# Mixer weight units: rounding on ScalarE, remainders on VectorE at fixed places, none on GpSimd

## The chip, the cores and the metric

The kernel runs on one core of one Trainium2 chip. A core has five engines that run their own instruction streams and meet through semaphores: TensorE (PE in the profile) multiplies matrices and writes to PSUM, VectorE (DVE) and ScalarE (ACT) work on SBUF and PSUM, GpSimd (POOL) works on SBUF, and SyncE (SP) only starts DMA transfers here. The metric is the device time of one execution in microseconds, lower is better.

## The reference, cut to what matters

Two layers. Each projects the 520 tokens (512 of a prompt, 8 samples) with one combined matrix, feeds the columns to three token mixers, joins their outputs with an output matrix, and then runs a mixture of 16 experts:

```python
for l in range(DEPTH):
    proj = jnp.einsum('btd,de->bte', x, w_in[l])
    xa, ga, qb, fb, vb, gb, qc, kc, vc, gc = jnp.split(proj, pts, axis=-1)
    ya, ... = _rglru_mixer(xa, ga, ...)      # recurrence
    yb, ... = _hgrn2_mixer(qb, fb, vb, gb, ...)
    yc, ... = _retention_mixer(qc, kc, vc, gc, ...)
    y_mix = jnp.einsum('bte,ed->btd', jnp.concatenate([ya, yb, yc], axis=-1), w_out[l])
    x = _layernorm(ALPHA * x + y_mix, ln1_g[l], ln1_b[l])
    x = _layernorm(ALPHA * x + _moe(x, ...), ln2_g[l], ln2_b[l])
```

All of it is float32, with a float32 result.

## The kernel before

**Units.** TensorE multiplies float32 in a reduced form (fp32r). To keep precision each weight tile w is split into a rounded part, `high = round(w)`, and a remainder, `low = w - high`, and three products replace one (high x high, high x low, low x high). A weight tile of 128 x 1024 is a unit. A mixer has 36 units a layer: two for each of the 14 parts of the input projection, in the order `xa ga fb qb vb gb kc0 qc0 vc0 gc0 kc1 qc1 vc1 gc1` (part p has units 2p and 2p + 1), and eight for the output matrix, units 28 to 35. SyncE loads a unit into one of six `raw` slots; the split goes to one of four `ws` slots, each with a high and a low half.

**Who splits.** Units 0 to 3 are rounded by ScalarE (`first_highs`) and subtracted by VectorE (`first_lows`). Units 4 to 35 are done by GpSimd in `mixer_parts`: it waits for the raw slot and for `m_used` (TensorE's count of finished units, so that the split slot is free), rounds with a `tensor_scalar` (L473), drains, subtracts with a `tensor_tensor` (L475) and raises `m_low`. TensorE waits for `m_low` before each unit (`unit_low`), SyncE too before it loads the unit that takes the same raw slot, six units later. The experts' units, after the mixer, are rounded by ScalarE and subtracted by VectorE.

**What sets the order.** Each engine's program is written out by hand, and nothing reorders it. TensorE runs the parts in the order above with the mixers' own matmuls between them: after `qb` the recurrence's gates, then `vb`, `gb`, a transpose of the states, seven levels of HGRN2 scores, `kc0`, `qc0`, the HGRN2 output, then for each half j of the retention heads `vc`, `gc`, scores and outputs, with `kc1` and `qc1` in the first half; last the four columns of the output projection. PSUM is used in two halves of four banks (`turn`, `quad_free`), so a projection also waits until the one two turns ahead is evicted. ScalarE evicts every part: `part()` waits on `m_used` for that part. VectorE computes the recurrence's constants (`lamt`, L1403 to L1433), the convolution (L1448, L1450), the recurrence (L1457 to L1487), the levels, the `y` products (L1609), the rotations (L1630) and the scores (L1644, L1646). GpSimd, between its units, also multiplies by the rotations' sines (L499), four times a layer, at the places in `SINE_AFTER`.

Of the kernel before, what the change touches and what calls it, by code (L numbers as in the profile page):

```python
# [7 lines left out]
P = 128  # L8
TOK = SEQ + DEC_BATCH
# [26 lines left out]
SINE_AFTER = [2 * IN_PARTS.index(n) + 1 for n in ("vc0", "vc0", "qc1", "vc1")]  # L36
# [89 lines left out]
def build_program(nc, A, O):  # L126
# [6 lines left out]
    with ctx:  # L133
# [109 lines left out]
        def z(off, *dims):  # L243
# [42 lines left out]
          passes_known m_low m_used w_high v_split g_split e_used  # L286
# [179 lines left out]
        def _(pool):  # L466
            def mixer_parts(l, pairs, k):

                slot = k % RAW_SLOTS
                dst = [mixer_split(k, part) for part in range(2)]  # L470
                pool.wait_ge(mixer_raw_loaded[slot], l * (MIX_UNITS // RAW_SLOTS * 16) + (k // RAW_SLOTS + 1) * 16)
                wait_apart(pool, s["m_used"], l * MIX_UNITS + k - SPLIT_SLOTS + 1)
                nc.gpsimd.tensor_scalar(dst[0], raw[:, slot, :], 1.0, 0.0, ALU.mult, ALU.add)  # L473
                pool.drain()
                nc.gpsimd.tensor_tensor(dst[1], raw[:, slot, :], dst[0].bitcast(f32), ALU.subtract).then_inc(s["m_low"], 1)  # L475

# [10 lines left out]
            for l in range(DEPTH):  # L487
                pool.wait_ge(s["passes_known"], l + 1)
                before = pool.value_load(passes_i[0:1, l:l + 1], min_val=0, max_val=DEPTH * PASSES)
                pairs = pool.snap(before * PAIRS)  # L490
                rot = 0
                for k in range(MIX_UNITS):
                    if k >= FIRST_UNITS:
                        mixer_parts(l, pairs, k)

                    for _ in range(SINE_AFTER.count(k)):
                        pool.wait_ge(s["rot_swapped"], l * 4 + rot + 1)
                        sinb = table("sin").unsqueeze(1).to_broadcast([P, 2, TOK])
                        nc.gpsimd.tensor_tensor(c_swapped[rot % 2], c_swapped[rot % 2], sinb, ALU.mult).then_inc(s["rot_sin"], 1)  # L499
                        rot += 1  # L500
# [419 lines left out]
        def _(act):  # L920
# [14 lines left out]
            for l in range(DEPTH):  # L935
# [24 lines left out]

                def part():

                    b = turn()
                    parts[0] += 1
                    act.wait_ge(s["m_used"], l * MIX_UNITS + 2 * parts[0])
                    return b, ps[:, b:b + 4, 0:HALF]
# [206 lines left out]

                for k in (KC - 2, KC - 1):
                    act.wait_ge(s["y_c"], 4 * l + k - KC + 5)
                    nc.scalar.activation(ysT[:, 0, k, :], y32[:, k, :], ACT.Copy).then_inc(s["y_high"], 1)
# [820 lines left out]
```

## Time and profile before

| | before |
|---|---|
| median of 3 runs | 1702.54 us (1695.67 to 1703.29) |
| profiled execution, time | 1705.9 us |
| its span, first to last instruction | 1704.0 us |
| mean granted TensorE clock in it | 0.852 of full speed |
| busy TensorE / VectorE / ScalarE / GpSimd | 1328.0 / 1044.7 / 746.5 / 323.9 us |
| the span's last chain, by engine | TensorE 46%, VectorE 22%, issue 12%, ScalarE 8%, GpSimd 1% |

The two mixers take about 16 to 430 us and 875 to 1270 us of the span; routing, the experts and the second normalization lie between and behind them. A timeline row gives the start in us, the length in us, the engine, the line of the kernel, the operation, what it writes and reads, how many instructions were merged, and in brackets how long the engine had been idle before it and what ended that. Shares of busy time over the whole span mix stages with different limits, so rows of one stage are read.

### The profile page before, as it was taken

The page shows a single profiled execution, that of the slowest core. Times are in us where ns is not written, and L with a number is a line of the kernel's source. Part 1 is how long each engine was busy: PE and PEld are TensorE (multiplying, and loading weights), DVE is VectorE, ACT ScalarE, POOL GpSimd, SP SyncE. Part 2 cuts the span into 40 slices and gives each one's busy share as a digit, 9 for nine tenths or more (in the row PEclk, how much of TensorE's full clock was granted, in tenths as well). Part 3 has the DMA queues.
Part 4 walks back from the last instruction along what each step waited for, and adds up shares of the span by engine and source line. Part 5 has one row for each costly group of instructions (what it writes and reads, how often), then busy time and mean ns, then how long its engine had stood idle before and what let it go on. Part 6 is the DMA issues. An engine that isn't in the chain of part 4 may idle for free.

```text
span 1704.0 us, 23141 instructions
## 1 busy us (share of the span) xinstructions
PE 1328.0 (78%) x8114; PEld 1158.6 (68%) x8114; DVE 1044.7 (61%) x1268; ACT 746.5 (44%) x804; POOL 323.9 (19%) x190
## 2 busy tenths in 40 slices
PE   7668989979419999999059589898783399999960
PEld 7667879769318777777059588787772387777750
DVE  3487260642538888887653953525425388888857
ACT  2231211210328888887423312121102488888853
POOL 1530152602120000000215313344111200000010
PEclk9885888969759999999569768798896699999995
DMA  7740131323068999998502201222220699999943
GB/s 192 239 136 2 52 112 53 99 61 116 1 223 323 386 375 396 389 393 290 188 19 82 63 25 32 83 87 65 78 99 18 246 374 392 394 397 392 393 162 120
DMA packets 169948, 321.50 MB, mean 189 GB/s; under 512 B 42968, under 2 KB 106128, under 8 KB 169744
## 3 DMA queue, kind: packets, MB, share of 16 engines
q1 hardware_dynamic: 126128, 248.37, 40.2%
q10 hardware_dynamic: 38624, 53.30, 9.0%
q0 software_dynamic: 5120, 18.81, 2.8%
q8 instruction: 48, 0.79, 0.2%
q14 instruction: 28, 0.23, 0.0%
HBM read 278.16 MB, written 42.31 MB: 188 GB/s over the span
## 4 chain that ended last, share of the span: by engine, by line
PE 46%; DVE 22%; issue 12%; ACT 8%; DVEq 4%; DMA 3%; ACTq 2%; SPq 2%; POOL 1%; POOLq 0%
PE ps L582 12%; PE ps L889 8%; PE ps L784 6%; DVE ws L1881 4%; PE ps L866 4%; PE ps L590 3%; ACT ws L1242 2%; DVE ws_more L1881 2%; PE ps L638 2%; PE ps L730 2%; SPq L383 1%; DVE x L1739 1%; DVE x L1737 1%; DMA xd<-x,di 1%; PE ps L848 1%
## 5 line engine op out<-in xcount | busy, mean ns | idle before, releaser
L582 PE MATMUL ps<-xsT,ws 128*128 128x260 f32 x2112 | 273.1, 294 | 23.8 <-ACTq L977 13.9
L582 PEld LDWEIGHTS ps<-xsT,ws 128*128 128x128 f32 x2112 | 270.4, 200 | 26.2 <-ACTq L977 14.1
L866 PE MATMUL ps<-ws,XeT 128*128 128x512 f32 x1152 | 276.3, 396 | 1.5 <-DVE XeT L1887 1.5
L866 PEld LDWEIGHTS ps<-ws,XeT 128*128 128x128 f32 x1152 | 215.4, 189 | 48.0 <-issue 2.3
L475 POOL TENSOR_TENSOR ws<-raw,ws 128x1024 fp32r<-128x1024 f32 x64 | 163.6, 2556 | 11.8 <-issue 2.9
L1881 DVE TENSOR_TENSOR ws<-raw,ws 128x1024 fp32r<-128x1024 f32 x128 | 152.0, 1220 | 19.0 <-ACT ws L1242 18.7
L473 POOL TENSOR_SCALAR ws<-raw 128x1024 fp32r<-128x1024 f32 x64 | 81.6, 1275 | 371.9 <-issue 346.4
L1242 ACT ACTIVATE ws<-raw 128x1024 fp32r<-128x1024 f32 x128 | 129.0, 1055 | 19.2 <-PE ps L889 15.6
L784 PE MATMUL ps<-ws,xsT 128*128 128x256 f32 (+1 forms) x960 | 121.0, 290 | 10.6 <-DVE xsT L1702 10.6
L784 PEld LDWEIGHTS ps<-ws,xsT 128*128 128x128 f32 (+1 forms) x960 | 114.6, 178 | 16.8 <-issue 11.1
L523 POOL DMA_INDIRECT yb<-yd,do x4 | 3.5, 872 | 641.7 <-DMA yd<-yb 641.1
L1881 DVE TENSOR_TENSOR ws<-raw_a,ws 128x1024 fp32r<-128x1024 f32 x96 | 111.9, 1216 | 3.3 <-ACT ws L1242 3.0
L1242 ACT ACTIVATE ws<-raw_a 128x1024 fp32r<-128x1024 f32 x96 | 98.7, 1058 | 13.2 <-PE ps L866 13.2
L889 PE MATMUL ps<-ws,hT 128*128 128x512 f32 x384 | 95.8, 399 | 0.0
L889 PE MATMUL ps<-ws_more,hT 128*128 128x512 f32 x384 | 94.8, 396 | 0.0
L866 PE MATMUL ps<-ws_more,XeT 128*128 128x512 f32 x384 | 94.6, 395 | 0.0
L590 PE MATMUL ps<-ws,xsT 128*128 128x256 f32 (+1 forms) x720 | 87.1, 282 | 4.4 <-DVEq L1623 3.6
L1887 DVE TENSOR_TENSOR XeT<-ps,XeT 128x1024 fp32r<-128x1024 f32 x32 | 39.1, 1220 | 81.7 <-ACT XeT L1255 81.7
L590 PEld LDWEIGHTS ps<-ws,xsT 128*128 128x128 f32 (+1 forms) x720 | 81.6, 169 | 10.1 <-DVEq L1623 4.4
L848 PE MATMUL ps<-tab,Xe 128*128 128x128 f32 x256 | 36.8, 293 | 64.7 <-DMA Xe<-xd 64.7
L889 PEld LDWEIGHTS ps<-ws_more,hT 128*128 128x128 f32 x384 | 72.2, 188 | 17.1
L866 PEld LDWEIGHTS ps<-ws_more,XeT 128*128 128x128 f32 x384 | 72.2, 188 | 16.9
(349 smaller groups left out, 2044.9 us busy)
## 6 DMA issues: line engine op xcount, KB each, us to landing
raw<-in_exp_w_up SPq DMA_DIRECT2D x96, 512.0 KB, 8.5
raw<-in_exp_w_gate SPq DMA_DIRECT2D x64, 512.0 KB, 8.4
raw<-in_w_in SPq DMA_DIRECT2D x56, 512.0 KB, 4.1
raw_b<-in_exp_w_gate SPq DMA_DIRECT2D x48, 512.0 KB, 8.7
raw_a<-in_exp_w_down SPq DMA_DIRECT2D x48, 512.0 KB, 5.1
raw_b<-in_exp_w_down SPq DMA_DIRECT2D x48, 512.0 KB, 7.6
raw_a<-in_exp_w_up SPq DMA_DIRECT2D x32, 512.0 KB, 8.5
raw<-in_exp_w_down SPq DMA_DIRECT2D x32, 512.0 KB, 8.6
```

Source lines behind the costliest of these rows:

```text
L473: nc.gpsimd.tensor_scalar(dst[0], raw[:, slot, :], 1.0, 0.0, ALU.mult, ALU.add)
L475: nc.gpsimd.tensor_tensor(dst[1], raw[:, slot, :], dst[0].bitcast(f32), ALU.subtract).then_inc(s["m_low"], 1)
L582: op = nc.tensor.matmul(ps[:, b + 2 * c + th, 0:HALF], w[a][:, k, c * P:(c + 1) * P], xsT[:, bb, 4 * half + k, th * HALF:(th + 1) * HALF], ...
L590: op = nc.tensor.matmul(ps[0:r, b + t % 4, 256 * (t // 4):256 * (t // 4) + 256], xsT[:, bb, 4 * half + k, t * P:t * P + r], w[a][:, k, :], ...
L638: op = nc.tensor.matmul(ps[:, b + 2 * (h % 2) + t // 2, at:at + w], kk[pr, c, sl], q, start=True, stop=True, skip_group_check=True)
L784: op = nc.tensor.matmul(ps[0:r, b + t % 4, 256 * (t // 4):256 * (t // 4) + 256], ysT[:, bb, 4 * half + k, t * P:t * P + r], w[a][:, k, :], ...
L848: op = nc.tensor.transpose(ps[:, 2 * e + k // 4, (k % 4) * P:(k % 4) * P + SLOTS], rows[:, k, :], ident)
L866: op = nc.tensor.matmul(ps[:, 2 * e + m, :], XeT[:, bb, e, 2 * q + kk, :], w[a][:, kk, :], start=q + kk + i3 == 0, stop=q == 3 and kk == 1 ...
L889: op = nc.tensor.matmul(ps[:, 4 + 2 * e + half, :], hT[:, e, bb, q, :], expert_split(k0, a)[:, half * 512:half * 512 + 512], start=q + i3 ...
L1242: nc.scalar.activation(expert_split(k, 0), expert_raw(k), ACT.Copy).then_inc(s["w_high"], 1)
L1881: TT(expert_split(k, 1), expert_raw(k), expert_split(k, 0).bitcast(f32), ALU.subtract)\
L1887: TT(XeT[:, 1, e].rearrange("p k c -> p (k c)"), ps[:, 2 * e:2 * e + 2, :].rearrange("p b c -> p (b c)"), XeT[:, 0, e].rearrange("p k c -> ...
```

## The change

GpSimd's `mixer_parts` goes, with its place in GpSimd's loop; the four sine multiplications a layer stay, now without units between them. ScalarE gets `mixer_highs(p)`, which rounds the two units of part p, and calls it in `part()` ahead of the eviction of part p - 1 (from the second part on), and for units 30 to 35 behind the last square root. VectorE gets `mixer_lows(p)`, which waits for the roundings (`m_high`) and subtracts, at sixteen written places a layer. The `ws` and `raw` slots, the loads and TensorE's program are unchanged.

```diff
-SINE_AFTER = [2 * IN_PARTS.index(n) + 1 for n in ("vc0", "vc0", "qc1", "vc1")]
...
         @block.gpsimd
-            def mixer_parts(l, pairs, k):
-                slot = k % RAW_SLOTS
-                dst = [mixer_split(k, part) for part in range(2)]
-                pool.wait_ge(mixer_raw_loaded[slot], l * (MIX_UNITS // RAW_SLOTS * 16) + (k // RAW_SLOTS + 1) * 16)
-                wait_apart(pool, s["m_used"], l * MIX_UNITS + k - SPLIT_SLOTS + 1)
-                nc.gpsimd.tensor_scalar(dst[0], raw[:, slot, :], 1.0, 0.0, ALU.mult, ALU.add)
-                pool.drain()
-                nc.gpsimd.tensor_tensor(dst[1], raw[:, slot, :], dst[0].bitcast(f32), ALU.subtract).then_inc(s["m_low"], 1)
...
-                for k in range(MIX_UNITS):
-                    if k >= FIRST_UNITS:
-                        mixer_parts(l, pairs, k)
-                    for _ in range(SINE_AFTER.count(k)):
-                        pool.wait_ge(s["rot_swapped"], l * 4 + rot + 1)
...
+                for rot in range(4):
+                    pool.wait_ge(s["rot_swapped"], l * 4 + rot + 1)
...
         @block.scalar
+                def mixer_highs(p):
+                    for k in (2 * p, 2 * p + 1):
+                        act.wait_ge(mixer_raw_loaded[k % RAW_SLOTS], l * (MIX_UNITS // RAW_SLOTS * 16) + (k // RAW_SLOTS + 1) * 16)
+                        act.wait_ge(s["m_used"], l * MIX_UNITS + k - SPLIT_SLOTS + 1)
+                        nc.scalar.activation(mixer_split(k, 0), raw[:, k % RAW_SLOTS, :], ACT.Identity).then_inc(s["m_high"], 1)
                 def part():
                     b = turn()
                     parts[0] += 1
+                    if parts[0] > 1:
+                        mixer_highs(parts[0])
                     act.wait_ge(s["m_used"], l * MIX_UNITS + 2 * parts[0])
...
+                for p in range(len(IN_PARTS) + 1, len(IN_PARTS) + 2):
+                    mixer_highs(p)
                 for k in (KC - 2, KC - 1):
                     act.wait_ge(s["y_c"], 4 * l + k - KC + 5)
                     nc.scalar.activation(ysT[:, 0, k, :], y32[:, k, :], ACT.Copy).then_inc(s["y_high"], 1)
+                for p in range(len(IN_PARTS) + 2, MIX_UNITS // 2):
+                    mixer_highs(p)
...
         @block.vector
+                def mixer_lows(p):
+                    for k in (2 * p, 2 * p + 1):
+                        dve.wait_ge(s["m_high"], l * (MIX_UNITS - FIRST_UNITS) + k - FIRST_UNITS + 1)
+                        TT(mixer_split(k, 1), raw[:, k % RAW_SLOTS, :], mixer_split(k, 0).bitcast(f32), ALU.subtract)\
+                            .then_inc(s["m_low"], 1)
+                mixer_lows(2)
                 dve.wait_ge(s["xa_sb"], l + 1)
...
                 dve.sem_inc(s["u_ready"], 1)
+                mixer_lows(3)
+                mixer_lows(4)
...
                 dve.sem_inc(s["ratio_ready"], 1)
+                mixer_lows(5)
                 dve.wait_ge(s["k_sig"], l + 1)
...
                 dve.sem_inc(s["clamped"], 1)
+                mixer_lows(6)
...
                 dve.sem_inc(s["p_ready"], 1)
+                mixer_lows(7)
...
                 dve.sem_inc(s["s_ready"], 1)
+                mixer_lows(8)
...
                         dve.sem_inc(s[name], 1)
                     turn()
                     turn()
+                    mixer_lows(9 + 4 * j)
                     dve.wait_ge(s["v_c"], n2)
...
                     dve.sem_inc(s["cvx_ready"], 1)
+                    mixer_lows(10 + 4 * j)
...
                     dve.sem_inc(s["cs_ready"], 1)
+                    if j == 0:
+                        mixer_lows(11)
...
                     dve.sem_inc(s["cd_ready"], 1)
+                    if j == 0:
+                        mixer_lows(12)
...
+                mixer_lows(15)
                 for k in (KC - 2, KC - 1):
                     dve.wait_ge(s["y_high"], l * 5 + k - KC + 6)
...
                     column_stats(cc, 4)
+                    if cc < 2:
+                        mixer_lows(16 + cc)
```

Three places, as the two programs have them in order. The rows give the line, the operation, what is written and read (`mixer` and `y` are the mixers' scratch, `ws` the split, `raw` the loaded unit), the shape and a count. The first is VectorE at the head of a layer, between the last of the constants and the convolution. Before:

```order
L1433 SCALAR_TENSOR_TENSOR c<-lamt 128x2
L1435 MEMSET mixer 128x2x3
L1437 COPY mixer<-csst 128x24 x2
L1448 TENSOR_SCALAR mixer<-mixer,convw,convb 128x512
L1448 TENSOR_SCALAR mixer<-mixer,convw,convb 128x8
```

And now:

```order
L1428 SCALAR_TENSOR_TENSOR c<-lamt 128x2
L1430 MEMSET mixer 128x2x3
L1432 COPY mixer<-csst 128x24 x2
L1441 TENSOR_TENSOR ws<-raw,ws 128x1024 x2
L1451 TENSOR_SCALAR mixer<-mixer,convw,convb 128x512
L1451 TENSOR_SCALAR mixer<-mixer,convw,convb 128x8
```

The remainders of `fb`, units 4 and 5, came in between the constants and the convolution. The second place is VectorE in the recurrence. Before:

```order
L1457 TENSOR_SCALAR mixer<-mixer 128x1040
L1458 TENSOR_TENSOR mixer<-mixer 128x1040
L1460 RECIPROCAL mixer<-mixer 128x1040
L1462 TENSOR_TENSOR mixer<-mixer 128x1040
L1465 TENSOR_SCALAR mixer<-mixer 128x1040
L1470 TENSOR_SCALAR mixer<-mixer,oml,lb 128x520
```

And now:

```order
L1441 TENSOR_TENSOR ws<-raw,ws 128x1024 x4
L1462 TENSOR_SCALAR mixer<-mixer 128x1040
L1463 TENSOR_TENSOR mixer<-mixer 128x1040
L1465 RECIPROCAL mixer<-mixer 128x1040
L1467 TENSOR_TENSOR mixer<-mixer 128x1040
L1470 TENSOR_SCALAR mixer<-mixer 128x1040
L1441 TENSOR_TENSOR ws<-raw,ws 128x1024 x2
L1476 TENSOR_SCALAR mixer<-mixer,oml,lb 128x520
```

Those of `qb` and `vb` stand ahead of it, those of `gb`, units 10 and 11, behind its first five steps. The third place is VectorE from the HGRN2 output to the scores of the first retention half. Before:

```order
L1604 RECIPROCAL mixer<-mixer 128x1040
L1606 SCALAR_TENSOR_TENSOR mixer<-mixer,ng 128x1040
L1609 TENSOR_TENSOR y<-mixer 128x1040
L1630 TENSOR_TENSOR mixer<-mixer 128x1040 x2
L1637 TENSOR_TENSOR mixer<-mixer,tab 8x1024 x2
L1644 TENSOR_TENSOR mixer<-ps,tab 128x1024
L1646 TENSOR_TENSOR mixer<-mixer,tab 128x1024
```

And now:

```order
L1613 RECIPROCAL mixer<-mixer 128x1040
L1615 SCALAR_TENSOR_TENSOR mixer<-mixer,ng 128x1040
L1618 TENSOR_TENSOR y<-mixer 128x1040
L1639 TENSOR_TENSOR mixer<-mixer 128x1040 x2
L1441 TENSOR_TENSOR ws<-raw,ws 128x1024 x2
L1647 TENSOR_TENSOR mixer<-mixer,tab 8x1024 x2
L1441 TENSOR_TENSOR ws<-raw,ws 128x1024 x2
L1655 TENSOR_TENSOR mixer<-ps,tab 128x1024
L1657 TENSOR_TENSOR mixer<-mixer,tab 128x1024
```

The remainders of `gc0`, units 18 and 19, now stand behind the two rotation sums, and those of `kc1` behind the samples' values.

## Rows read from the trace of the kernel before

**Rows 1.** Page, groups: line engine op, tiles, count | busy, mean ns | idle before
```profile
L475 POOL TENSOR_TENSOR ws<-raw,ws 128x1024 fp32r<-128x1024 f32 x64 | 163.6, 2556 | 11.8 <-issue 2.9
L1881 DVE TENSOR_TENSOR ws<-raw,ws 128x1024 fp32r<-128x1024 f32 x128 | 152.0, 1220 | 19.0 <-ACT ws L1242 18.7
L1242 ACT ACTIVATE ws<-raw 128x1024 fp32r<-128x1024 f32 x128 | 129.0, 1055 | 19.2 <-PE ps L889 15.6
```
**Rows 2.** Timeline, TensorE, layer 0: projections `fb`+`qb`, `gb`, state transposes, `gc1`
```profile
56.26 24.78 PE L582 MATMUL ps<-xsT,ws 128*128 128x260 f32 x192 [13.91 <-ACTq L977]
...
99.17 11.61 PE L582 MATMUL ps<-xsT,ws 128*128 128x260 f32 x96
117.77 0.58 PE L618 MATMUL ps<-tab,outst 128*20 128x128 f32 x2 [6.99 <-DVEq L1488]
...
314.70 11.61 PE L582 MATMUL ps<-xsT,ws 128*128 128x260 f32 x96
```
**Rows 3.** Groups of VectorE's instructions in 36 to 55 us (layer 0's constants)
```profile
L1428 DVE TENSOR_SCALAR lamt<-lamt 128x2 f32<-128x2 f32 x8 | 6.9, 863 | 0.6
L1426 DVE TENSOR_TENSOR lamt<-lamt 128x2 f32<-128x2 f32 x8 | 6.2, 780 | 0.6
L1422 DVE TENSOR_SCALAR oml<-lb 128x2 f32<-128x2 f32 x1 | 1.0, 970 | 0.3 <-issue 0.3
```
**Rows 4.** The same groups in 875 to 883.2 us (layer 1's constants)
```profile
L1428 DVE TENSOR_SCALAR lamt<-lamt 128x2 f32<-128x2 f32 x8 | 1.4, 169 | 0.6
L1426 DVE TENSOR_TENSOR lamt<-lamt 128x2 f32<-128x2 f32 x8 | 1.3, 161 | 0.6
```
**Rows 5.** Timeline, TensorE, layer 1: the first four projections
```profile
875.38 47.73 PE L582 MATMUL ps<-xsT,ws 128*128 128x260 f32 x384 [2.40 <-DVEq L1392]
```
**Rows 6.** Timeline, GpSimd, layer 0's head: the remainder of unit 4
```profile
40.29 2.40 POOL L475 TENSOR_TENSOR ws<-raw,ws 128x1024 fp32r<-128x1024 f32 x1 [0.51 <-DMA raw<-in_w_in]
```
**Rows 7.** Timeline, VectorE, the same moment
```profile
40.37 2.34 DVE L1426 TENSOR_TENSOR lamt<-lamt 128x2 f32<-128x2 f32 x1
```
**Rows 8.** Timeline, VectorE, layer 0's recurrence
```profile
90.39 0.70 DVE L1457 TENSOR_SCALAR mixer<-mixer 128x1040 f32<-128x1040 f32 x1 [27.38 <-ACTq L1006]
...
100.35 1.39 DVE L1465 TENSOR_SCALAR mixer<-mixer 128x1040 f32<-128x1040 f32 x1
...
106.94 3.42 DVE L1475 TENSOR_TENSOR mixer<-mixer 128x1040 f32<-128x1040 f32 x1
...
113.50 2.24 DVE L1479 TENSOR_TENSOR mixer<-mixer,h 128x16 f32<-128x16 f32 x1
```
**Rows 9.** Timeline, TensorE: `gc0`, scores, next matmuls, `kc1`; layer 1's next matmuls
```profile
224.04 11.61 PE L582 MATMUL ps<-xsT,ws 128*128 128x260 f32 x96
235.49 1.95 PE L713 MATMUL ps<-mixer 128*128 128x128 f32 x16
...
241.66 7.19 PE L730 MATMUL ps<-mixer 8*128 8x512 f32 x8 [3.14 <-DVEq L1649]
...
265.75 14.29 PE L582 MATMUL ps<-xsT,ws 128*128 128x260 f32 x96
...
1084.57 7.19 PE L730 MATMUL ps<-mixer 8*128 8x512 f32 x8 [3.25 <-DVEq L1649]
```
**Rows 10.** Timeline, VectorE, layer 0: `y` product, rotation sums of both halves
```profile
225.52 1.92 DVE L1609 TENSOR_TENSOR y<-mixer 128x1040 f32<-128x1040 f32 x1
227.56 5.23 DVE L1630 TENSOR_TENSOR mixer<-mixer 128x1040 f32<-128x1040 f32 x2
...
310.72 5.43 DVE L1630 TENSOR_TENSOR mixer<-mixer 128x1040 f32<-128x1040 f32 x2
```
**Rows 11.** Stretches: from:to, length, busy of PE PEld DVE ACT POOL, PEclk, DMA, GB/s
```profile
99.17:110.78 11.61, 11.61 (x98) 11.40 (x96) 11.26 (x9) 4.92 (x5) 8.21 (x4) 1.00 0.48 145
...
240.00:242.00 2.00, 0.34 (x1) 0.34 (x2) 1.39 (x1) 0.30 (x1) 0.31 (x1) 0.68 0.16 37
```
**Rows 12.** Timeline, VectorE, layer 0: the last two `y` remainders
```profile
375.01 3.44 DVE L1702 TENSOR_TENSOR xsT<-y,xsT 128x520 fp32r<-128x520 f32 x2
```

More of the change, by code:

```diff
@@ L285, in build_program @@
         SEMS = """waits_apart ident_loaded kept_sb tables_loaded params_loaded zeroed params_ready small_in small_exp prob_exp lg_shifted x_tile_ready
-          passes_known m_low m_used w_high v_split g_split e_used
+          passes_known m_high m_low m_used w_high v_split g_split e_used
           xT_ps xT_high xT_low
@@ L489, in _ @@
                 before = pool.value_load(passes_i[0:1, l:l + 1], min_val=0, max_val=DEPTH * PASSES)
-                pairs = pool.snap(before * PAIRS)
-                rot = 0
-                for k in range(MIX_UNITS):
-                    if k >= FIRST_UNITS:
-                        mixer_parts(l, pairs, k)
-                    for _ in range(SINE_AFTER.count(k)):
-                        pool.wait_ge(s["rot_swapped"], l * 4 + rot + 1)
-                        sinb = table("sin").unsqueeze(1).to_broadcast([P, 2, TOK])
-                        nc.gpsimd.tensor_tensor(c_swapped[rot % 2], c_swapped[rot % 2], sinb, ALU.mult).then_inc(s["rot_sin"], 1)
-                        rot += 1
+                for rot in range(4):
+                    pool.wait_ge(s["rot_swapped"], l * 4 + rot + 1)
+                    sinb = table("sin").unsqueeze(1).to_broadcast([P, 2, TOK])
+                    nc.gpsimd.tensor_tensor(c_swapped[rot % 2], c_swapped[rot % 2], sinb, ALU.mult).then_inc(s["rot_sin"], 1)
                 xt = x[:, GPSIMD_TILE, :]
```

## The prediction

> **What bounds the kernel now.** I read the times first, then TensorE's timeline for its gaps, then VectorE's and GpSimd's timelines at those gaps. The profiled execution took 1705.9 us, its span 1704.0; the median of the three runs is 1702.54, so a difference found in the trace is added to that median. The change touches only the token mixer of each of the two layers (about 16 to 430 us and 875 to 1270 us), so I read only there. TensorE does the projections part by part in a fixed order, and the reader should look at what ends its gaps. None ends with GpSimd. In layer 0 it stands still 13.91 us before `fb`, until ScalarE has evicted `xa`, and 6.99 us before the state transposes, until VectorE's recurrence is done [rows 2]. After `gc0` it stands still 3.14 us for VectorE's handling of the scores, 3.25 us in layer 1 [rows 9]. So VectorE and its handshakes with ScalarE set the mixer's pace. GpSimd works ahead in its own queue, a mean 2.56 us for a remainder beside its rounding [rows 1], and TensorE never waits for it.
>
> GpSimd does touch the path in another way. The constants' sixteen two-element instructions and the one on `oml` take 6.9 + 6.2 + 1.0 us in layer 0 [rows 3]; the same sixteen take 1.4 + 1.3 in layer 1, where GpSimd is mostly idle at that point [rows 4]. One of them starts at 40.37 and lasts 2.34 us, ending at 42.71; a GpSimd remainder starts at 40.29, lasts 2.40 and ends at 42.69 [rows 6, 7]. VectorE's instruction stood until GpSimd's was over.
>
> **The change part by part.** It removes 64 roundings and 64 remainders from GpSimd, adds 64 roundings of 1.055 us to ScalarE and 64 remainders of 1.22 us to VectorE (both prices from the experts' units, same shape) [rows 1], so some 39 us of VectorE and 34 us of ScalarE a layer. What counts is where each pair stands.
>
> *Head of layer 0 (units 4, 5).* Without GpSimd the constants take what they take in layer 1: 14.1 - (1.4 + 1.3 + 0.16) = 11.2 us less, and the eviction of `xa` moves up by as much. `fb` then waits for one rounding and one remainder behind that eviction: 1.06 + 1.22 + 0.1 of handshakes = 2.4. The second unit follows 1.2 us later, under the first one's matmuls. `fb` starts at 56.26 - 11.2 + 2.4 = 47.4 instead of 56.26, after TensorE's previous end (56.26 - 13.91 = 42.35) [rows 2], so the gain is not cut off: **-8.8**. The convolution behind the remainders has `fb` and `qb` (24.78 us) to hide it. In layer 1 four projections run 47.73 us without a gap [rows 5], which covers both: 0.
>
> *`gb` (units 10, 11), both layers.* Their remainders stand behind the recurrence's tanh part. VectorE starts that at 90.39 and ends it at 100.35 + 1.39; without the lock the last instruction takes 0.70, as the same shape does at 90.39 [rows 8], so unit 10 is ready at 101.1 + 1.25 = 102.4. `gb` started at 99.17 [rows 2]: a new gap of 3.2 us, and `gb` ends at 114.0. VectorE pays 2.4 for the pair but gets back 2.2 (3.42 to 1.22), 2.1 (2.24 to 0.16) and 0.7 [rows 4, 8] or more, so its states come before 115 and TensorE's own end is last. Level 0 also waits for ScalarE's eviction of `gb`, 1.2 us more. It starts at 115.3 against 117.77 + 0.58 = 118.35: 3.05 gained at full clock. In a gap the granted clock can fall from 2.4 to 1.2 GHz: in 240 to 242 us, the end of the 3.14 us gap, its mean was 0.68, while the `gb` of before ran at 1.00 [rows 11]. What a fallen clock costs the next projections: 24.78 for two against 2 x 11.61 [rows 2] is 1.6, and 14.29 for one against 11.61 [rows 9] is 2.7. So the gain is 0.35 to 3.05; the gap is as long as the 3.14 one, hence I take the fall at 1.6: 1.45 a layer, **-2.9**.
>
> *`gc0` (units 18, 19), both layers.* This is the costly place. `vc0` and `gc0` ran back to back, `gc0` from 224.04 to 235.65 [rows 9]. Now unit 18's remainder stands behind VectorE's two rotation sums, and those behind the `y` product. That product starts at 225.52 and lasts 1.92, the two sums 5.23 [rows 10]; unlocked, with 1.22 each and 0.1 between, the sums end at 225.52 + 3 x 1.24 + 0.2 = 229.45 and the remainder at 230.75. ScalarE rounds after the `y` product and two load issues, in time. TensorE gets a gap of 6.75 us, and the clock falls: 1.6 to 2.7 more; I take 1.6, from the row whose gap, like this one, comes straight after projections. Given back: from the end of the scores (235.49 + 1.95 = 237.44) to the next matmuls at 241.66 were 4.2 us [rows 9], because VectorE came late and was locked; unlocked it is two products and handshakes, 2.6. Net 6.75 + 1.6 - 1.6 = 6.8 a layer, with bounds 5.2 (no fall) and 7.9. The next wait, for `co`, only moves along. **+13.6** for both.
>
> *`gc1` (units 26, 27).* The sums of the second half start at 310.72 [rows 10]; 310.72 + 2 x 1.24 + 0.2 + 1.25 = 314.65 against `gc1`'s 314.70 [rows 2]. Free, but with no cover: whatever VectorE loses there, TensorE waits.
>
> *End of the mixer (units 30, 31).* Two remainders, 2.4 us, now stand before the last two `y` remainders. Those took 3.44 us for two half-size ones that unlocked need about 1.3 [rows 12], since GpSimd's remainder of that moment goes. 0 to +0.4 a layer; I set it against like reliefs at the scores of the second half: 0.
>
> *The rest.* Units 6 to 9, 12 to 17, 20 to 25, 28, 29 and 32 to 35 are rounded while ScalarE waits for a projection, and subtracted where VectorE waits for TensorE or ScalarE: 0. If such cover were gone, a pair would cost 2.4. Raw loads now wait for VectorE's remainders, three parts ahead: 0. What SP and GpSimd still do loses waits only.
>
> Sum: -8.8 - 2.9 + 13.6 = +1.9, so 1702.54 + 1.9 = **1704.4**.
>
> **The rivals.** *A, relief everywhere, no new waits.* If VectorE reached units 10 and 18 before TensorE does, the gaps would not come: -8.8, twice -5.0 at the states (the 2.2, 2.1, 0.7; the 2.4 is then hidden), twice -1.6 at the scores, sum -22.0, time 1680.5. It decides at 99.17 and 224.04. Against it speak the fixed order and the long VectorE work ahead (90.39 to 101.74) that no lock stretches. "Perfetto Trace Analysis" of the Trainium skill, section "Optimizing Scalar/DVE Operations", would have it so: since GpSimd and VectorE share a read port, shifting work between those two might not help, so taking it off GpSimd should cost VectorE little. By that rule the time is A's; the trace agrees on the lock (2.34 us beside 2.40) but not on a cost of nothing, since the reader of the result is TensorE.
>
> *B, slower: the clock.* Each of three new waits a layer drops the clock at the dear price of 2.7, and `gc1` waits too. `gb` then gains 0.35, `gc0` costs 7.9, `gc1` 0.8 + 2.7 = 3.5: -8.8 + 2 x (7.9 + 3.5 - 0.35) = +13.3, time 1715.8. It decides at 314.70: a remainder of unit 26 that comes later than that by enough for the clock to fall. For it: cover of 0.05 us only. Against: a wait of under a microsecond.
>
> *C, the change doesn't do what it says at the head.* Layer 0's constants also run beside loads and zero stores, layer 1's don't. If that traffic stretched them, the head gives +2.4 instead of -8.8: sum +13.1, time 1715.6. Against it: the ends at 42.71 and 42.69 [rows 6, 7].
>
> **How the numbers follow.** A measurement of this kernel tells 0.5% (8.5 us) from no change: faster is below 1694.0, slower above 1711.1. Forecast 0.72, A 0.08, B 0.13, C 0.05, and 0.02 for a faster one between the forecast and A. The forecast's own ends: no clock falls, -8.8 - 6.1 + 10.4 = -4.5, or 1698.0; all fall at 2.7, -8.8 - 0.7 + 15.8 = +6.3, or 1708.8. Run-to-run spread and the small terms widen it to 1695 to 1713, which leaves out A and the far ends of B and C. Faster 0.10, same 0.72, slower 0.18.
>
> **What would show it.** Right: constants of 0.16 us in layer 0; `fb` near 47.4; a gap near 3 us before `gb` and near 6.7 us before `gc0`, ended by VectorE's remainder, with the clock at 1.2 GHz after the second; no gap before `gc1`. Wrong: a gap before a projection that I set at 0, VectorE still stretched with GpSimd idle, or `gc0` starting near the end of `vc0`.

## The result

The changed kernel takes 1689.58 us in the median of six runs (1684.73 to 1695.61). The kernel before took 1702.84 in six (1694.82 to 1704.81). The ratio is 0.9932, with a 95% interval of 0.9906 to 0.9957: 0.7% faster, 13.3 us. That lies below the range of the prediction, between its forecast and its rival A, a place to which it gave a chance of 0.02. The profiled execution of after took 1695.61 us, the slowest of its six. Two more profiles of the same kernel, shown with the experiments, took 1685.55 and 1677.74.

The page of after, first part (busy us, share of the span, instructions):

```profile
PE 1323.9 (78%) x8114; PEld 1156.8 (68%) x8114; DVE 1050.8 (62%) x1332; ACT 810.5 (48%) x868; POOL 78.5 (5%) x62
```

VectorE took over 64 remainders of 1.22 us, 78 us in all, and is busy only 6 us longer than before (1044.7). Without GpSimd beside it, its own work became 72 us shorter.

Timeline of after, TensorE, layer 0: `fb`+`qb`, `gb`, transposes, `gc0`, the matmuls behind the scores, `kc1`, `qc1`; then `gb`, `gc0`, the matmuls behind the scores and `kc1` of layer 1. These answer to [rows 2] and [rows 9]; lines L582 and L730 of before are L564 and L712 now.

```profile
48.09 25.63 PE L564 MATMUL ps<-xsT,ws 128*128 128x260 f32 x192 [5.44 <-DVE ws L1441]
...
95.58 14.29 PE L564 MATMUL ps<-xsT,ws 128*128 128x260 f32 x96 [3.26 <-DVE ws L1441]
109.71 0.38 PE L600 MATMUL ps<-tab,outst 128*20 128x128 f32 x2
...
222.43 14.01 PE L564 MATMUL ps<-xsT,ws 128*128 128x260 f32 x96 [5.78 <-DVE ws L1441]
...
240.89 3.69 PE L712 MATMUL ps<-mixer 8*128 8x512 f32 x8 [1.58 <-DVEq L1660]
...
259.81 11.71 PE L564 MATMUL ps<-xsT,ws 128*128 128x260 f32 x96
...
275.07 11.73 PE L564 MATMUL ps<-xsT,ws 128*128 128x260 f32 x96 [1.80 <-DVEq L1632]
...
934.78 14.51 PE L564 MATMUL ps<-xsT,ws 128*128 128x260 f32 x96 [3.27 <-DVE ws L1441]
...
1061.94 14.08 PE L564 MATMUL ps<-xsT,ws 128*128 128x260 f32 x96 [5.66 <-DVE ws L1441]
...
1080.47 3.69 PE L712 MATMUL ps<-mixer 8*128 8x512 f32 x8 [1.58 <-DVEq L1660]
...
1099.35 11.70 PE L564 MATMUL ps<-xsT,ws 128*128 128x260 f32 x96
```

The new waits are there, at `gb` and at `gc0`, ended by VectorE's remainder (L1441), of the size that was forecast, and the projections behind them are slowed. What was not forecast stands behind the scores: the gap there is 1.58 instead of 3.14 us, the eight matmuls behind it take 3.69 instead of 7.19, and `kc1` takes 11.71 instead of 14.29 [rows 9]. Layer 1 shows the same.

Timeline of after, VectorE, layer 0: one of the constants, the remainders for `gb`, the two rotation sums, the remainders for `gc0`, the two products behind the scores:

```profile
40.07 0.16 DVE L1421 TENSOR_TENSOR lamt<-lamt 128x2 f32<-128x2 f32 x1
...
94.20 2.36 DVE L1441 TENSOR_TENSOR ws<-raw,ws 128x1024 fp32r<-128x1024 f32 x2
...
218.34 2.60 DVE L1639 TENSOR_TENSOR mixer<-mixer 128x1040 f32<-128x1040 f32 x2
221.06 2.36 DVE L1441 TENSOR_TENSOR ws<-raw,ws 128x1024 fp32r<-128x1024 f32 x2
...
238.26 1.22 DVE L1655 TENSOR_TENSOR mixer<-ps,tab 128x1024 f32<-128x1024 f32 x1 [10.10 <-PE ps L695]
239.41 1.22 DVE L1657 TENSOR_TENSOR mixer<-mixer,tab 128x1024 f32<-128x1024 f32 x1
```

The constant that lasted 2.34 us beside GpSimd [rows 7] lasts 0.16; the two sums of 5.23 [rows 10] last 2.60.

Now the same work cut into stretches. The columns are from:to, length, busy us of PE, PEld, DVE, ACT and POOL, then the mean granted clock (1.00 is 2.4 GHz, 0.50 is 1.2), DMA share and GB/s. Length less PE is TensorE's idle time; since both kernels run the same matmuls, a difference in PE is a difference of the clock. First the stretch from the start of `vc0` to the matmuls behind the scores, then from there to `vc1`, then each layer from `fb` to the output projection. Before:

```profile
209.54:241.66 32.12, 28.99 (x244) 27.95 (x242) 23.35 (x9) 8.82 (x11) 28.34 (x14) 0.98 0.47 134
...
241.66:300.46 58.80, 51.69 (x292) 45.63 (x292) 8.99 (x14) 7.63 (x9) 10.54 (x6) 0.75 0.15 47
...
56.26:378.60 322.34, 271.74 (x1964) 249.47 (x1965) 163.62 (x178) 75.26 (x84) 107.05 (x54) 0.81 0.26 79
875.38:1218.16 342.78, 292.26 (x2156) 269.54 (x2157) 177.14 (x213) 78.00 (x90) 122.56 (x62) 0.84 0.20 60
```

After:

```profile
201.00:240.89 39.89, 32.54 (x244) 31.26 (x242) 21.02 (x13) 12.50 (x15) 3.81 (x2) 0.88 0.33 95
...
240.89:290.36 49.47, 42.55 (x292) 38.92 (x293) 13.63 (x18) 11.76 (x14) 3.75 (x2) 0.93 0.22 67
...
48.09:366.03 317.94, 266.07 (x1964) 246.00 (x1965) 170.78 (x205) 101.40 (x111) 9.59 (x4) 0.84 0.28 88
865.38:1205.94 340.56, 289.02 (x2156) 269.22 (x2157) 176.85 (x241) 106.60 (x119) 9.57 (x4) 0.85 0.20 59
```

The late `gc0` makes the first stretch 7.8 us longer (39.89 against 32.12). The next one is 9.3 shorter (49.47 against 58.80), and hardly for its idle time, which goes from 7.1 to 6.9: TensorE is busy 9.1 us less with the same matmuls. Over a whole mixer TensorE idles 1.3 us more than before in layer 0 (51.9 against 50.6) and 1.0 more in layer 1, and is busy 5.7 and 3.2 us less. So the idle time went as forecast, slightly up, and the clock paid for more than that.

The moments at which the clock changes show where. After, from the matmuls behind the scores on:

```profile
240.90:244.50 3.60, 3.60 (x8) 1.39 (x8) 0.00 (x0) 0.20 (x1) 0.00 (x0) 1.00 0.00 0
244.70:248.00 3.30, 3.30 (x16) 3.22 (x16) 2.35 (x2) 0.00 (x0) 0.00 (x0) 0.50 0.00 0
```

Before, the same matmuls:

```profile
242.00:248.70 6.70, 6.70 (x8) 2.15 (x7) 0.00 (x0) 0.00 (x0) 0.00 (x0) 0.50 0.19 67
```

Before, the clock was down when these eight matmuls began (0.68 at the end of the gap [rows 11]), so they ran at 1.2 GHz throughout. After, they ran whole at 2.4 GHz, and the clock fell only behind them.

### The profile page after: what moved, and what is told of

Its sections match the earlier page's. It is cut to its first block, busy times and chain, and to the rows that moved or that the text cites. A ratio compares the mean times of both kernels' runs of the same rounds, so it can differ in the third digit from the quotient of the medians.

```text
span 1693.8 us, 23077 instructions
## 1 busy us (share of the span) xinstructions
PE 1323.9 (78%) x8114; PEld 1156.8 (68%) x8114; DVE 1050.8 (62%) x1332; ACT 810.5 (48%) x868; POOL 78.5 (5%) x62
## 4 chain that ended last, share of the span: by engine, by line
PE 47%; DVE 21%; issue 12%; ACT 8%; DVEq 3%; DMA 3%; ACTq 2%; SPq 2%; POOL 1%; POOLq 0%
PE ps L564 15%; PE ps L871 8%; PE ps L766 6%; DVE ws L1899 4%; PE ps L848 4%; ACT ws L1237 2%; DVE ws_more L1899 2%; PE ps L572 2%; SPq L382 2%; PE ps L620 2%; DVE x L1757 2%; DVE x L1755 1%; DMA xd<-x,di 1%; PE ps L830 1%; PE ps L712 1%
## 5 line engine op out<-in xcount | busy, mean ns | idle before, releaser
L564 PE MATMUL ps<-xsT,ws 128*128 128x260 f32 x2112 | 278.2, 297 | 33.3 <-DVE ws L1441 23.4
L564 PEld LDWEIGHTS ps<-xsT,ws 128*128 128x128 f32 x2112 | 275.0, 203 | 37.1 <-issue 29.6
L1899 DVE TENSOR_TENSOR ws<-raw,ws 128x1024 fp32r<-128x1024 f32 x128 | 152.0, 1221 | 19.0 <-ACT ws L1237 18.1
L1237 ACT ACTIVATE ws<-raw 128x1024 fp32r<-128x1024 f32 x128 | 129.0, 1055 | 19.1 <-PE ps L871 15.6
L766 PE MATMUL ps<-ws,xsT 128*128 128x256 f32 (+1 forms) x960 | 119.7, 288 | 11.3 <-DVE xsT L1718 11.3
L1441 DVE TENSOR_TENSOR ws<-raw,ws 128x1024 fp32r<-128x1024 f32 x64 | 75.4, 1219 | 64.3 <-ACT ws L948 62.3
L948 ACT ACTIVATE ws<-raw 128x1024 fp32r<-128x1024 f32 x64 | 64.6, 1051 | 81.2 <-PE ps L766 47.1
L830 PEld LDWEIGHTS ps<-tab,Xe 128*128 128x128 f32 x256 | 35.8, 195 | 67.8 <-DMA Xe<-xd 65.3
```

The costliest lines, as they stand in the source:

```text
L564: op = nc.tensor.matmul(ps[:, b + 2 * c + th, 0:HALF], w[a][:, k, c * P:(c + 1) * P], xsT[:, bb, 4 * half + k, th * HALF:(th + 1) * HALF], ...
L766: op = nc.tensor.matmul(ps[0:r, b + t % 4, 256 * (t // 4):256 * (t // 4) + 256], ysT[:, bb, 4 * half + k, t * P:t * P + r], w[a][:, k, :], ...
L830: op = nc.tensor.transpose(ps[:, 2 * e + k // 4, (k % 4) * P:(k % 4) * P + SLOTS], rows[:, k, :], ident)
L948: nc.scalar.activation(mixer_split(k, 0), raw[:, k % RAW_SLOTS, :], ACT.Identity).then_inc(s["m_high"], 1)
L1237: nc.scalar.activation(expert_split(k, 0), expert_raw(k), ACT.Copy).then_inc(s["w_high"], 1)
L1441: TT(mixer_split(k, 1), raw[:, k % RAW_SLOTS, :], mixer_split(k, 0).bitcast(f32), ALU.subtract)\
```

## The experiments

**Theory 1.** VectorE, freed of GpSimd, shortens TensorE's gap behind the scores (3.14 to 1.58 us), and with a short gap the clock stays up through the matmuls of the first half, `kc1` and `qc1`. **Theory 2, the rival.** The gap doesn't matter: what shifts the clock is that `gc0` now comes late and stands directly before the scores, or mere chance. In kernels that start from before, lines behind GpSimd's loop carry numbers two higher (L732 for L730); L712 is that line in after.

**Head alone.** The kernel before, with GpSimd held until VectorE has made a layer's constants:

```diff
                 for k in range(MIX_UNITS):
+                    if k == FIRST_UNITS:
+                        pool.wait_ge(s["params_ready"], l + 1)
                     if k >= FIRST_UNITS:
                         mixer_parts(l, pairs, k)
```

> The kernel before with one added wait: GpSimd starts its units of a layer only when VectorE has made that layer's constants. It measures the head of the program alone. By both theories the constants of layer 0 take 0.2 us each instead of 1 to 7, the first matmuls of the mixer start 8 to 9 us earlier and the rest keeps its gaps: about 1694. If the constants were late for their transfers and not for GpSimd, nothing changes: 1702.

Measured: 1692.73 us, ratio 0.9952 (0.9935 to 0.9968), 9.0 us under the 1701.74 of before. Its TensorE timeline, layer 0, `fb`+`qb`, transposes, the matmuls behind the scores:

```profile
46.45 25.66 PE L584 MATMUL ps<-xsT,ws 128*128 128x260 f32 x192 [4.12 <-POOL ws L475]
...
108.85 0.58 PE L620 MATMUL ps<-tab,outst 128*20 128x128 f32 x2 [7.00 <-DVEq L1490]
...
233.46 7.19 PE L732 MATMUL ps<-mixer 8*128 8x512 f32 x8 [3.14 <-DVEq L1651]
```

And the stretch of layer 0's constants, in the columns of the stretches above:

```profile
36.50:42.50 6.00, 5.83 (x49) 5.62 (x48) 3.83 (x27) 0.31 (x1) 0.08 (x1) 1.00 0.92 301
```

`fb` starts 9.8 us earlier, and the 7.0 and 3.14 us gaps of before are unchanged. The sixteen constants take 2.7 us here, with GpSimd all but idle (0.08 us) and the DMA engines 0.92 busy: it was not the loads that stretched them. The head is GpSimd's lock on VectorE and is worth the 8.8 us of the prediction. What the whole change gains beyond the head is then only some 4 us, which the two intervals don't tell from nothing.

**Scores alone.** The kernel before, with GpSimd held at unit 20 until VectorE has summed the first half's state. `gc0` stays on time, and VectorE is undisturbed behind the scores:

```diff
                 for k in range(MIX_UNITS):
+                    if k == 20:
+                        pool.wait_ge(s["cs_ready"], l * 2 + 1)
                     if k >= FIRST_UNITS:
                         mixer_parts(l, pairs, k)
```

> The kernel before with one added wait: GpSimd holds its third group of units (from unit 20 on) back until VectorE has written the state sums of the first half, in each layer. The weights of the gate constants stay rounded as they were, so their wait of before (none of this kernel) is not added; VectorE's products and sums behind the scores are freed of GpSimd. Theory 1 (the length of TensorE's gap behind the scores decides the clock after it): the gap goes from 3.1 to about 1.6 us, L712 behind it takes 3.7 us instead of 7.2, kc1 11.7 instead of 14.3, and a layer gains 3 us of VectorE's and some 8 to 9 of the clock, so about 1680. Theory 2 (what shifts the clock is that the matmuls of the gate constants stand directly before the scores or are compressed there, not the gap): the gap shrinks, L712 still takes 7.2 us and a layer gains only 2 to 3 us, so about 1697.

Measured: 1695.13 us, ratio 0.9957 (0.9934 to 0.998): 6.6 us, near the 1697 of theory 2. TensorE, layer 0, behind the scores and `kc1`:

```profile
237.73 6.69 PE L732 MATMUL ps<-mixer 8*128 8x512 f32 x8 [1.58 <-DVEq L1651]
...
261.06 13.78 PE L584 MATMUL ps<-xsT,ws 128*128 128x260 f32 x96
```

And in stretches, from the start of the gap:

```profile
236.20:238.10 1.90, 0.37 (x1) 0.29 (x2) 1.26 (x2) 1.63 (x3) 0.00 (x0) 1.00 0.00 0
238.40:244.40 6.00, 6.00 (x9) 1.89 (x7) 0.00 (x0) 0.00 (x0) 0.00 (x0) 0.50 0.00 0
```

The gap shrank as it did in after, but the matmuls behind it still took 6.69 us (5.80 in layer 1). So theory 1 as I put it falls: a short gap alone doesn't keep the clock up. The gap starts at 236.15 (237.73 - 1.58) and the clock falls between 238.1 and 238.4, some 2.1 us later; in before the gap starts at 238.52 and the clock falls at 240.7 (0.68 in the mean of 240 to 242 [rows 11]), 2.2 us later. Counted from the start of the gap, the fall has not moved.

**A longer gap.** The kernel after, with two more products of VectorE behind the first half's scores:

```diff
+                    if j == 0:
+                        qdt = table("qdec").rearrange("p (h c) -> p h c", h=4)[:, 0:2].unsqueeze(2).to_broadcast([P, 2, 4, P])
+                        for _ in range(2):
+                            TT(c_qd, c_q[:, :, 0:SEQ].rearrange("p h (t c) -> p h t c", t=4), qdt, ALU.mult)
+                            dve.drain()
```

> The kernel after with two more VectorE products of 1.22 us each (the decayed queries written twice more, to the same values) behind the scores of the first half in each layer, which lengthen TensorE's gap there from 1.6 to about 4 us. Theory 1: the clock falls as in the kernel before, L712 takes about 7 us, kc1 14.3, and a layer loses 2.4 us of the products and 8 to 9 of the clock: about 1711. Theory 2: only the products are paid, 2.4 us a layer: about 1694.5.

Measured: 1700.92 us, ratio to before 1.0001 (0.9978 to 1.0025), 11.3 us over the 1689.58 of after. The products lengthen the two gaps by 2.6 us each, 5.2; the other 6 us are what is left for the clock. TensorE, layer 0, the same two places:

```profile
239.12 6.18 PE L712 MATMUL ps<-mixer 8*128 8x512 f32 x8 [4.18 <-DVEq L1665]
...
262.00 14.17 PE L564 MATMUL ps<-xsT,ws 128*128 128x260 f32 x96
```

And in stretches, from the start of the eight matmuls:

```profile
239.20:240.10 0.90, 0.90 (x3) 0.41 (x4) 0.00 (x0) 0.00 (x0) 0.00 (x0) 1.00 0.00 0
240.30:246.00 5.70, 5.70 (x9) 2.12 (x9) 0.59 (x1) 0.00 (x0) 0.00 (x0) 0.50 0.00 0
```

So the rival falls as well, as far as it said that the gap doesn't matter. `gc0` is as late here as in after, and with the longer gap the eight matmuls are slow again. But the longer gap has not brought the clock down sooner: the fall, at 240.2, comes 5.3 us after the start of the gap (239.12 - 4.18), and in after, at 244.6, it comes 5.3 us after its start too (240.89 - 1.58). The eight matmuls start 2.6 us later and so run mostly behind the fall. The size is in the middle: 3 us of clock a layer, not 8 to 9.

**`gc0` on time.** The kernel after, with units 18 and 19 rounded and subtracted earlier:

```diff
-                    if parts[0] > 1:
+                    if parts[0] > 1 and parts[0] != 9:
...
                 keep(kept[1])
+                mixer_highs(9)
...
                     TT(dst, kept[i], table("cos").unsqueeze(1).to_broadcast([P, 2, TOK]), ALU.mult)
+                mixer_lows(9)
...
-                    mixer_lows(9 + 4 * j)
+                    if j == 1:
+                        mixer_lows(13)
```

> The kernel after with the weights of the first half's gate constants (units 18 and 19) made earlier: ScalarE rounds them behind its copy of the keys, and VectorE takes their remainders before its state sums, so that TensorE finds them ready when the values' matmuls are done. Theory 1: the 5.8 us wait of the gate constants goes, their matmuls take 11.7 instead of 14 us, the gap behind the scores stays near 1.6 us and the clock stays up: up to 8 us a layer, about 1674. Theory 2 (the late gate constants are what keeps the clock up behind the scores): the clock falls behind the scores as in the kernel before, and what the earlier weights gain is lost there: 1687 to 1690.

Measured: 1675.74 us, ratio 0.9844 (0.9802 to 0.9886), 13.8 us under after. TensorE, layer 0: `gc0`, behind the scores, `kc1`:

```profile
211.34 11.61 PE L564 MATMUL ps<-xsT,ws 128*128 128x260 f32 x96
...
227.41 6.27 PE L712 MATMUL ps<-mixer 8*128 8x512 f32 x8 [1.58 <-DVEq L1663]
...
250.49 14.04 PE L564 MATMUL ps<-xsT,ws 128*128 128x260 f32 x96
```

Two answers in one run. The late `gc0` did cost something that is still in the changed kernel: 6.9 us a layer by the medians (13.8 / 2), 4.9 by the profiles, where the stretch from `vc0` to the output projection is 161.0 us in the mean of this kernel's four profiled layers and 165.9 in the six of after. And with `gc0` on time the clock behind the scores falls early here, 2.5 us after the start of the gap and not 5.3, although the gap is as short.

**`gb` on time.** The kernel after, with units 10 and 11 rounded around the copy of the queries and subtracted before VectorE's wait for the gates:

```diff
-                    if parts[0] > 1:
+                    if parts[0] > 1 and parts[0] != 5:
                         mixer_highs(parts[0])
+                    if parts[0] == 4:
+                        mixer_highs(5, (0,))
...
                 act.sem_inc(s["q_silu"], 1)
                 act.sem_inc(quad_free[b // 4], 1)
+                mixer_highs(5, (1,))
...
                 mixer_lows(4)
+                mixer_lows(5)
...
-                mixer_lows(5)
                 dve.wait_ge(s["k_sig"], l + 1)
```

> The kernel after with the two weight units of the output gate (10 and 11) made earlier: ScalarE rounds them around its copy of the queries, and VectorE takes their remainders before it waits for the gates, where it is idle for 15 us. What it tells apart: whether the late output gate of the kernel after cost anything. Its matmuls started 3.3 us late and took 14.3 instead of 11.6, and the transposes behind it followed without the 7 us gap that they had before. Theory 1: VectorE, freed of GpSimd and of these two remainders, is early enough for the transposes, which move up by the 6 us of gap and clock: about 5.5 us a layer, 1679. Rival: VectorE's chain (recurrence, product) ends no earlier and the gap of before comes back: 1 to 2 us a layer, 1687. For the gate constants of the memory layer it is the kernel after: if their lateness and the short gap together keep the clock up, L712 behind the scores takes 3.7 us in both layers; if the moment of the fall is chance, it lies anywhere from 3.7 to 7.

Measured: 1682.83 us, ratio 0.9897 (0.9844 to 0.995), 6.75 under after, 3.4 a layer: between theory and rival. TensorE, layer 0: `gb`, transposes, the second group of level matmuls:

```profile
89.73 11.61 PE L564 MATMUL ps<-xsT,ws 128*128 128x260 f32 x96
101.18 0.38 PE L600 MATMUL ps<-tab,outst 128*20 128x128 f32 x2
...
117.37 3.68 PE L620 MATMUL ps<-mixer 64*128 64x64 f32 x32 [12.75 <-DVEq L1566]
```

From `fb` on, the transposes come 6.2 us sooner than in after (101.18 - 45.77 against 109.71 - 48.09), but those level matmuls only 4.5 (71.60 against 76.07 from `fb`), because their wait for VectorE's exponents has grown from 11.0 to 12.75 us. That wait took part of the gain.

**Both on time.** The two edits above together.

> The kernel after with both moves, of the output gate's units and of the first gate constants' units. Expected as the sum of the two: 13.8 us of the gate constants (measured alone) and 11 of the output gate, about 1665; by the rival on the output gate 1673. Behind the scores the clock should fall early (L712 about 6 us or more) if the lateness of the gate constants is what keeps it up, and at any moment if it is chance.

Measured: 1667.45 us, ratio 0.9811 (0.9768 to 0.9853), the fastest of all: 22 us under after, 33 under before, near the sum of the two moves (about 1665). TensorE, behind the scores, layer 0 and layer 1:

```profile
225.23 3.69 PE L712 MATMUL ps<-mixer 8*128 8x512 f32 x8 [1.58 <-DVEq L1666]
...
1047.38 6.57 PE L712 MATMUL ps<-mixer 8*128 8x512 f32 x8 [1.57 <-DVEq L1666]
```

One execution, the same code, the same gap, `gc0` on time in both: the clock fell late in one layer and early in the other.

**The same kernels again.** Whether the moment of the fall belongs to a kernel or changes from one execution to the next, only more profiles can tell. Four kernels were run unchanged: after twice (1685.55 and 1677.74 us), before (1704.83), `gc0` on time (1674.56), and both on time (1665.51).

> The kernel after unchanged, for a second profile. If late gate constants and a short gap together keep the clock up, L712 behind the scores takes 3.7 us and kc1 11.7 us in both layers again. If the moment at which the clock falls is chance, L712 takes another time (up to 6.3) and the 8 to 9 us between the scores and vc1 are not all there, while the mean granted clock is still over that of the kernel before.

> The kernel after unchanged, for a third profile: late gate constants, short gap. By lateness: the fall 2.9 to 3.9 us after the start of L712 in both layers, as in the two profiles before it. By chance: anywhere from 0 to 4 us.

> The kernel before unchanged, for a second profile. If the 3.1 us gap always brings the clock down at once, L730 behind the scores takes 7.2 us and kc1 14 us in both layers again; if it is chance, some of these come out at the high clock.

> The kernel with the first gate constants early, unchanged, for a second profile: the same question. By lateness: the fall within 0.5 to 1.5 us of the start of L712, as in its first profile (1.0 and 0.9). By chance: anywhere from 0 to 4 us.

> The kernel with both units early, unchanged, for a second profile: gate constants on time, short gap. In its first profile the clock fell 3.4 us after the start of L712 in layer 0 and 0.7 us after it in layer 1. If late gate constants push the fall back, it lies within 0.5 to 1.5 us of the start of L712 in most layers here; if it is chance, it is spread from 0 to 4 us.

After, second profile, behind the scores and `kc1` in layer 0:

```profile
235.48 4.36 PE L712 MATMUL ps<-mixer 8*128 8x512 f32 x8 [1.58 <-DVEq L1660]
...
256.54 14.33 PE L564 MATMUL ps<-xsT,ws 128*128 128x260 f32 x96
```

After, third profile, the first of these:

```profile
237.20 3.70 PE L712 MATMUL ps<-mixer 8*128 8x512 f32 x8 [1.57 <-DVEq L1660]
```

Before, second profile:

```profile
241.41 7.19 PE L730 MATMUL ps<-mixer 8*128 8x512 f32 x8 [3.27 <-DVEq L1649]
```

`gc0` on time, second profile, layer 1 with its `kc1`:

```profile
1061.81 5.35 PE L712 MATMUL ps<-mixer 8*128 8x512 f32 x8 [1.57 <-DVEq L1663]
...
1082.34 11.70 PE L564 MATMUL ps<-xsT,ws 128*128 128x260 f32 x96
```

Both on time, second profile, layer 1:

```profile
1050.98 3.74 PE L712 MATMUL ps<-mixer 8*128 8x512 f32 x8 [1.58 <-DVEq L1666]
```

The duration of these eight matmuls tells where in them the clock fell: 7.2 us is a fall before or at their start, 3.7 one at their end or behind it. The last column is the time from the start of the gap, where TensorE ends the work of the scores, to the fall of the granted clock. All profiles together (layer 0, layer 1):

| kernel | gap before them, us | `gc0` | the eight matmuls, us | `kc1`, us | fall after the gap's start, us |
|---|---|---|---|---|---|
| before | 3.14, 3.25 | on time | 7.19, 7.19 | 14.29, 14.46 | 2.2, 2.5 |
| before, again | 3.27, 3.18 | on time | 7.19, 7.19 | 14.34, 14.52 | 2.4, 2.5 |
| head alone | 3.14, 2.93 | on time | 7.19, 7.18 | 14.44, 11.71 | 2.5, 3.0 |
| a longer gap | 4.18, 4.19 | late | 6.18, 6.05 | 14.17, 14.32 | 5.3, 5.4 |
| scores alone | 1.58, 1.57 | on time | 6.69, 5.80 | 13.78, 12.98 | 2.1, 3.0 |
| `gc0` on time | 1.58, 1.58 | on time | 6.27, 6.29 | 14.04, 14.12 | 2.5, 2.5 |
| `gc0` on time, again | 1.57, 1.57 | on time | 6.35, 5.35 | 14.03, 11.70 | 2.5, 3.5 |
| both on time | 1.58, 1.57 | on time | 3.69, 6.57 | 11.70, 14.15 | 5.2, 2.2 |
| both on time, again | 1.57, 1.58 | on time | 3.69, 3.74 | 11.71, 11.70 | 5.3, 5.1 |
| after | 1.58, 1.58 | late | 3.69, 3.69 | 11.71, 11.70 | 5.3, 5.4 |
| after, again | 1.58, 1.57 | late | 4.36, 4.27 | 14.33, 14.41 | 4.5, 4.6 |
| after, third | 1.57, 1.58 | late | 3.70, 3.69 | 11.72, 11.71 | 5.4, 5.2 |
| `gb` on time | 1.58, 1.58 | late | 3.69, 3.70 | 11.70, 11.71 | 5.2, 5.4 |

With a gap of 2.9 us or more the eight matmuls were slow in all eight cases (6.05 to 7.19). With a gap of 1.6 and `gc0` late they took under 4.4 us in all eight. With a gap of 1.6 and `gc0` on time, three of ten took 3.7 us and seven 5.35 to 6.69.

The last column tells what the gap's length does and what it doesn't do. The fall doesn't move with it. With `gc0` late it came 5.3 and 5.4 us after the start of the 4.2 us gaps and 4.5 to 5.4 after that of the short ones; with `gc0` on time it came 2.2 to 3.0 us after the start of the gaps of 3 us and, in seven of ten layers, 2.1 to 3.5 after that of the short ones. A short gap lets the eight matmuls start sooner, so that more of them are done when the clock falls; this part of theory 1 stands.

Late falls, 4.5 us or more after the start of the gap, came with `gc0` late in ten of ten layers, and with `gc0` on time in three of sixteen, all three in the kernel with both units on time. But a late fall doesn't need a late projection. In the second half of the heads `gc1` is on time and the gap is 1.6 us in every kernel made from after, and there the fall came anywhere from 2.0 to 5.4 us after the gap's start (18 layers). What the recorded expectations called lateness held in the third profile of after (3.8 and 3.7 us after the start of the eight matmuls), in one layer of the second of `gc0` on time (0.9, the other 1.9), and in neither of the second of both on time (3.7 and 3.5). Executions of one kernel differ too: `kc1` of after ran in 11.7 us in the first and third profile and in 14.3 and 14.4 in the second. Whether the lateness of `gc0` itself pushes the fall back, or those were favourable executions, these runs don't settle.

## Why the prediction was wrong

*The head, -8.8: right.* The constants take 0.16 us, `fb` starts at 48.09 (forecast 47.4) in the first profile, and the head alone measured 9.0 us. Rival C is out.

*`gb`, -1.45 a layer: within its bounds.* The gap is 3.26 us (forecast 3.2), and the idle time from `fb` to `kc0` fell by 2.4 us (forecast 3.05). The clock took 2.7 (14.29 against 11.61) where I chose 1.6, so that `kc0` starts 0.45 us sooner from `fb` on (100.96 against 101.41): the near end of the bounds, 0.35. In layer 1, counted from the layer's first projection, it is 1.6 us sooner (123.07 against 124.66). With `gb` on time the same stretch of layer 0 took 96.45 (142.22 - 45.77).

*`gc0`, +6.8 a layer: right as to the wait, wrong as a net.* The gap is 5.78 us against 6.75, the fallen clock costs 2.4 against 1.6, and the gap behind the scores shrank by the 1.6 us that were given back. Taking the wait away gained 6.9 a layer by the medians, but that this is near 6.8 is luck: that run keeps the shorter gap, so the forecast to hold against it is 6.75 + 1.6 = 8.35, and the clock behind the scores falls earlier in it. Over the whole stretch from `vc0` to the output projection, after is not 6.8 us a layer longer than before but 1.8 shorter (165.9 in the mean of six profiled layers, 167.7 in four).

Rival A, relief without new waits, is out, since the waits came. The Trainium skill, "Perfetto Trace Analysis", section "Optimizing Scalar/DVE Operations", says that moving operations between GpSimd and VectorE might not help, because the two share a read port. The trace agrees for VectorE's own time, which grew by 6 us for 78 us of work; it doesn't for the two places where TensorE waits for the remainder.

*The step that failed* is "The next wait, for `co`, only moves along", and with it the price of the clock. I charged the clock behind each new gap, 1.6 + 1.6 a layer, and credited the shortened gap behind the scores with its idle time alone; what the clock does to the matmuls behind it I put at nothing. But [rows 9, 11] already held that term: the clock was down when the eight matmuls behind the 3.14 us gap began, they took 7.19 us, and `kc1` took 14.29 where `gc0` took 11.61. From those matmuls to `vc1` TensorE is busy 51.7 and 50.3 us a layer with this work in both profiles of before, and 42.5 in both layers of the first and third profile of after; in its second it is 48.9 and 47.3. So the clock gave back 3 to 9 us a layer at a place where my sum has none. Two things went with it. The eight matmuls started 1.6 us sooner after the scores, as forecast; where that stood alone (scores alone: busy 50.4 and 47.4 us), it gave back 1.3 and 2.9. And the clock fell 2 to 3 us later after the scores. Why it did stays open; the runs show that it went together with a late `gc0`, and that the shorter gap didn't do it.

Over a whole mixer of the first profile TensorE's idle time went up by 1.3 and 1.0 us, near the 2.1 a layer that my terms make (-3.05 + 6.75 - 1.6), while the clock gave back 5.7 and 3.2 us instead of costing 3.2. The second and third profile of after agree: TensorE is busy 267.2 and 264.2 us in layer 0's mixer and 288.9 and 287.9 in layer 1's; before, in its second, 273.2 and 292.3. The longer gap shows the price of a gap in measured times: 2.6 us of gap cost 5.6 a layer. With the first profile's own terms the sum is -8.2 at the head, +2.3 of idle time and -8.9 of clock, -14.8, beside the measured -13.3; mine was +1.9. That the two lie so near is in part luck, since the clock's share differs from one profile to the next.

*`gc1`, 0, and the last remainders, 0: right in their own time.* `gc1` follows `vc1` without a gap, which takes its base from rival B, and the last two remainders of `y` take 1.30 instead of 3.44 us. From `vc1` to the output projection the layer is still 2.5 us shorter (75.67 against 78.14), again with nearly the same idle time. Here too a gap shrank, from 2.2 to 1.6 us before the second half's eight matmuls.

One difference I can put down to no edit. From layer 0's output projection to layer 1's first projection both kernels run nearly the same program; before took 496.8 us for it in both its profiles, after 499.4, 492.5 and 490.6 in its three. The first profile of after thus lies 2.6 us behind there, and 2.0 more behind the second mixer, which is why it shows 10 of the 13 us.

## What to carry to other kernels

Where TensorE's clock can fall, price each gap by its idle time and by the clock of the matmuls behind it, and do so for the gaps that shrink as well as for those that appear: what starts sooner may be done before the clock falls. Take an engine off a shared lock and its relief shows up wherever that engine is waited for; list all those places, and move the new work out of the ones where TensorE is the reader, since here that was worth some 20 us more. One profile is one draw of the clock: before a few us are put down to the code, look at a second profile of the same kernel.

## What the runs showed of the hardware

The moment of the fall is not fixed by the kernel: one kernel, both units on time, showed a fall at the end of the eight matmuls in three layers and within them in one. Nor did the length of the idle gap ahead of them move it: counted from the start of the gap it came at 5.3 and 5.4 us with gaps of 4.2 us and at 4.5 to 5.4 with gaps of 1.6, `gc0` being late in both. Where in the work the fall lay went with what it cost: the eight matmuls took anything from 3.69 to 7.19 us, and `kc1`, which starts some 20 us later, mostly followed: 11.7 us behind every group that took 3.7, and 13.0 to 14.5 behind the slower ones, two of which had 11.7 as well.

GpSimd's work beside VectorE is dear for VectorE even when TensorE never waits for GpSimd: without it VectorE's own work became 72 us shorter, small instructions most of all (2.34 to 0.16 us), and busy loads with GpSimd idle left the small ones at 0.16 to 0.17 us.
